# The last gate projection with its last tile in two halves of the tokens

### Which function is being tuned?

```
gate = jax.nn.sigmoid(rmsnorm(x, g_ple[i]) @ w_ple_gate[i])   # 512x1024 @ 1024x1024
x = x + gate * (p[i] @ w_ple_proj[i])
```

### Which lines change?

The first tile of the last chunk (tile 6) is made alone, in 24 matmuls of 512 columns. Then tile 7 is made in two halves of 256 tokens, 24 matmuls each, in two different PSUM banks. The scaling, the sigmoid, the product, the addition and the store of tile 7 are done for each half. The scaling of tile 6 stays where it was in VectorE's order; the additions of tiles 4 and 5, and the product and addition of tile 6, now stand ahead of the scaling of tile 7.

```diff
+HALVES = (slice(0, S // 2), slice(S // 2, S))
...
-            for k in range(KD):
+            for k in range(KD - 1):
                 sp.wait_ge(y_done, k + 1)
                 sp.dma_start(out_view[:, k, :], h[:, k, :]).then_inc(out_done, 16)
-
-            sp.wait_ge(out_done, 16 * KD)
+            for j, half in enumerate(HALVES):
+                sp.wait_ge(y_done, KD + j)
+                sp.dma_start(out_view[:, KD - 1, half], h[:, KD - 1, half]).then_inc(out_done, 16)
+
+            sp.wait_ge(out_done, 16 * (KD + 1))
...
             features_two(c, t, xb_hi, xb_lo, (xh_done, xl_done, X["ple"]), 11)
-            for s in range(2):
-                features((c + s) % 2, c + 2 + s, t + 4 + 2 * s, xb_hi, xb_lo)
+            features(c % 2, c + 2, t + 4, xb_hi, xb_lo)
+            slot = (c + 3) % 2
+            features(slot, c + 3, t + 6, xb_hi, xb_lo, n=1)
+            w_hi, w_lo = (w[slot][:, :].rearrange("p (k m) -> p k m", k=KD)[:, :, P:2 * P] for w in (whi, wlo))
+            for j, half in enumerate(HALVES):
+                bank_ready(t + 7 + j)
+                for k in range(KD):
+                    mm = products(ps[(t + 7 + j) % 4][:, 0:S // 2], w_hi[:, k, :], w_lo[:, k, :],
+                                  xb_hi[:, k, half], xb_lo[:, k, half], k == 0, k == KD - 1)
+                mm.then_inc(tile_done, 1)
...
                     k = 2 * u + a
+                    if k == KD - 1:
+                        break
                     bank_out(t + k)
                     if u:
                         act.wait_ge(gated_done, k - 1)
                     act.activation(silu_t[:, a, :], gate_t[:, a, :], ACT.Sigmoid).then_inc(silu_done, 1)
+            act.wait_ge(gated_done, KD - 2)
+            for j, half in enumerate(HALVES):
+                bank_out(t + KD - 1 + j)
+                act.activation(silu_t[:, 1, half], gate_t[:, 1, half], ACT.Sigmoid).then_inc(silu_done, 1)
...
                     k, tt = 2 * u + a, t + 2 * u + a
+                    if k == KD - 1:
+                        break
                     tile_ready(tt)
...
-            for k in (KD - 2, KD - 1):
-                dve.wait_ge(silu_done, N_SILU + k + 1)
-                dve.tensor_tensor(projected[:, k, :], projected[:, k, :], silu_t[:, k % 2, :], ALU.mult)\
+            k = KD - 2
+            dve.wait_ge(silu_done, N_SILU + k + 1)
+            dve.tensor_tensor(projected[:, k, :], projected[:, k, :], silu_t[:, k % 2, :], ALU.mult)\
+                .then_inc(gated_done, 1)
+            add_gated(k)
+            k = KD - 1
+            for j, half in enumerate(HALVES):
+                tt = t + k + j
+                tile_ready(tt)
+                dve.tensor_tensor(gate_t[:, 1, half], ps[tt % 4][:, 0:S // 2], rstd_f[:, half], ALU.mult)\
+                    .then_inc(bank_free[tt % 4], 1)
+                dve.wait_ge(silu_done, N_SILU + k + j + 1)
+                dve.tensor_tensor(projected[:, k, half], projected[:, k, half], silu_t[:, 1, half], ALU.mult)\
                     .then_inc(gated_done, 1)
-                add_gated(k)
+                dve.wait_ge(gated_done, k + j + 1)
+                dve.tensor_tensor(h[:, k, half], h[:, k, half], projected[:, k, half], ALU.add).then_inc(y_done, 1)
```

### What did one profiled run look like?

The page is one execution under the profiler, slowest core; times in us unless marked ns, Lnnn a source line. Parts: engine busy times, 40 slices in busy tenths (PEclk is TensorE's granted clock), DMA queues, the critical chain, the costliest instruction groups (busy, mean ns, idle before and its releaser), DMA issues.

```text
span 1876.1 us, 22760 instructions
## 1 busy us (share of the span) xinstructions
PE 1837.0 (98%) x8694; PEld 1500.8 (80%) x8694; DVE 915.3 (49%) x1132; ACT 613.2 (33%) x886; POOL 540.4 (29%) x344
## 2 busy tenths in 40 slices
PE   8999999999999999999999999999998999999997
PEld 7897788888888876788888888777776788888876
DVE  6746753333335765553333335497655432333356
ACT  4236632122223335422222124234344232222252
POOL 1210355141325530153224145231123220211232
PEclk9999999999999999999999999999999999999999
DMA  5534332232222224225222322311122222222231
GB/s 175 147 108 103 92 112 90 92 111 90 92 107 92 90 96 137 92 90 131 106 90 90 112 90 89 118 68 68 45 79 90 86 93 90 101 100 90 94 110 66
DMA packets 40558, 183.94 MB, mean 98 GB/s; under 512 B 5512, under 2 KB 12200, under 8 KB 21416
## 3 DMA queue, kind: packets, MB, share of 16 engines
q1 hardware_dynamic: 38224, 179.26, 28.3%
q10 hardware_dynamic: 2264, 3.72, 1.0%
HBM read 161.99 MB, written 3.67 MB: 88 GB/s over the span
## 4 chain that ended last, share of the span: by engine, by line
PE 86%; DVE 7%; ACT 2%; issue 2%; POOL 2%; DMA 1%; SPq 0%; DVEq 0%; ACTq 0%; POOLq 0%
PE ps L495 23%; PE ps L497 22%; PE ps L496 22%; PE ps L545 3%; PE ps L535 3%; PE ps L534 3%; PE ps L701 1%; PE ps L892 1%; PE ps L910 1%; PE ps L815 1%; PE ps L805 1%; POOL rstd_t L2098 1%; DVE ssq L1457 1%; DVE wlo L1445 1%; PE ps L608 1%
## 5 line engine op out<-in xcount | busy, mean ns | idle before, releaser
L1445 DVE TENSOR_TENSOR wlo<-raw,whi 128x2048 fp32r<-128x2048 f32 x142 | 350.9, 2471 | 323.3 <-ACT whi L1003 322.6
L1003 ACT ACTIVATE whi<-raw 128x2048 fp32r<-128x2048 f32 x149 | 284.3, 1908 | 375.8 <-PE ps L497 267.1
L495 PE MATMUL ps<-xb,whi 128*128 128x512 f32 x992 | 387.9, 391 | 4.7 <-DVE up_t L2025 1.7
L497 PE MATMUL ps<-xb,wlo 128*128 128x512 f32 x992 | 386.1, 389 | 0.0
L496 PE MATMUL ps<-xb,whi 128*128 128x512 f32 x992 | 386.0, 389 | 0.0
L495 PE MATMUL ps<-xa_hi,whi 128*128 128x512 f32 x788 | 308.3, 391 | 0.8 <-DVE wlo L1445 0.8
L497 PE MATMUL ps<-xa_hi,wlo 128*128 128x512 f32 x788 | 307.1, 390 | 0.0
L496 PE MATMUL ps<-xa_lo,whi 128*128 128x512 f32 x788 | 307.1, 390 | 0.0
L495 PEld LDWEIGHTS ps<-xb,whi 128*128 128x128 f32 x992 | 186.2, 188 | 45.8 <-issue 5.5
L497 PEld LDWEIGHTS ps<-xb,wlo 128*128 128x128 f32 x992 | 186.2, 188 | 38.9
L496 PEld LDWEIGHTS ps<-xb,whi 128*128 128x128 f32 x992 | 186.3, 188 | 38.4 <-issue 0.2
(11 more groups left out here) (318 smaller groups left out, 2534.1 us busy)
## 6 DMA issues: line engine op xcount, KB each, us to landing
raw<-wst SPq DMA_DIRECT2D x149, 1024.0 KB, 4.8
stage<-qk_split SPq DMA_DIRECT2D x64, 128.0 KB, 2.4
h<-xT ACTq DMA_DIRECT2D x4, 512.0 KB, 8.0
stage_k_lo<-qk_split SPq DMA_DIRECT2D x32, 64.0 KB, 2.0
mla_qn<-q_nope SPq DMA_DIRECT2D x8, 256.0 KB, 2.7
mla_v<-v_tok SPq DMA_DIRECT2D x8, 256.0 KB, 2.7
outT<-h SPq DMA_DIRECT2D x8, 256.0 KB, 2.0
bias_scratch<-bias_rows ACTq DMA_DIRECT2D x1, 1536.0 KB
```

The source lines that it names most:

```text
L495: pe.matmul(out, lhs_hi, rhs_hi, start=first, stop=False)
L497: return pe.matmul(out, lhs_lo, rhs_hi, start=False, stop=last)
L1003: act.activation(whi[slot][:, :], raw[slot][:, :], ACT.Copy).then_inc(whi_done, 1)
L1445: dve.tensor_tensor(wlo[slot][:, :], raw[slot][:, :], whi[slot][:, :].bitcast(F32), ALU.subtract).then_inc(wlo_done, 1)
```

### How fast was the old version?

| | |
|---|---|
| median of three runs | 1877.88 us (1877.08 to 1878.16) |
| the profiled execution's own time | 1877.93 us |
| its span | 1876.1 us |
| TensorE busy | 1837.0 us (98%), 8694 matmuls |
| VectorE busy | 915.3 us (49%) |
| ScalarE busy | 613.2 us (33%) |
| GpSimd busy | 540.4 us (29%) |
| mean granted clock of TensorE | 0.996 |
| stores of `outT` | 8 of 256 KB, 2.0 us each from issue to landing |

### Faster or slower?

The edit hardly moved the run time (-0.13%).

The changed kernel took 1875.28 us in the median of 22 runs (1872.63 to 1877.12), the kernel before 1877.41 us in 22 (1875.66 to 1879.04). The ratio is 0.9987, with a 95% interval of 0.9981 to 0.9993: faster, by 1.3 to 3.6 us. The two profiled executions differ by 2.6 us of span, 1876.1 against 1873.5.

What follows compares the result with a forecast made beforehand. TensorE was taken to bound the last 20 us, followed by a tail on one engine. Adding 0.32 us of matmuls and cutting the tail from 4.58 to 1.80 gave -2.46: 1877.88 becomes 1875.4 us, range 1874.3 to 1876.8.

Steps and rivals of the forecast that it cites:

- VectorE's older work: Last chunk: tile 6's scaling, sigmoid, product, addition and two older additions, some 3.4 us, fit while TensorE still runs.
- 48 matmuls of 256 columns: Tile 7 on TensorE: 48 x 0.12 = 5.76 us against 24 x 0.227 = 5.44, so TensorE ends 0.32 us later.
- The prediction's way to a slower kernel: Tile 7's short matmuls: weight loads of 0.19 us bound them, adding 3.7 us; tail returns 2.8, for about 1878.8.
- 4.58 to 1.80: Work behind the last matmul: only tile 7's second half remains, 1.8 us in all where 4.58 us stood before.
- three VectorE steps of 0.425 us: Behind the last matmul, second half of tile 7: VectorE steps timed as 128x256 additions and products take elsewhere.
- The sigmoid: Behind the last matmul, second half of tile 7: one sigmoid of about 0.4 us.
- the mis-sized term: The last store, at the end of the span: half as large, but counted as unchanged from 2.4 us.
- -2.46 was forecast: Sum for the whole change: +0.32 - (4.58 - 1.80) = -2.46 us, that is 0.13%.

Runs made afterwards that it cites:

- VectorE's order alone: From the kernel before: additions of tiles 4 and 5 put ahead of the scaling of tiles 6 and 7, TensorE's order untouched; 1877.25 us, ratio 0.9995.

### Why was the prediction right, and which of its terms was not?

**The main cause.** The kernel got faster by 2.1 us between the medians (1877.41 and 1875.28) and by about 2.4 by the ratio (0.9987, 0.9981 to 0.9993), mostly because VectorE's older work no longer stands behind the last matmul. Before, the tail, from the end of the last matmul to the end of the last addition, took 4.58 us; with the change it takes 1.82. Where tile 6 was made alone and tile 7 stayed whole, the stretch from the start of the last chunk to the end of the program was already 1.76 us shorter, of the 2.76 of the whole change.

**How much of the hit is luck.** The forecast of 1875.4 us lies 0.1 us from the measured median, and that closeness is luck. It was worked out from 1877.88, the median of three runs, which lies 0.47 above that of 22, and single executions of the kernel before lie up to 3.4 us apart. The times alone bound the gain only to 1.3 to 3.6 us; what bears the mechanism out is the traces.

**TensorE pays 0.3 us.** The prediction reckoned that 48 matmuls of 256 columns, one every 0.12 us, add 0.32 us over 24 of 512, one every 0.227. The trace has one every 0.120, and the last chunk takes 11.35 us from its first matmul to the end of the last, where it took 11.05: 0.30 more. The prediction's way to a slower kernel, that weight loads of 0.19 us each set the pace, did not come true: the loads are that long here too, and the matmuls still start every 0.120 us, so the loads overlap. The Trainium skill, "TensorE: Matmul & The Clock Gate", section "Back-to-back issue gap", gives N / 2.4 + 2.5 ns for the isolated gap at the full clock, by which I estimate 109 ns for 256 columns and 216 for 512. The traces show 120 and 227 in a row of many, some 11 ns more at both sizes. For a stream of weight loads and matmuls, which this is, the same section has about 131 ns at 512 columns. The trace does not agree, and its 227 ns decide.

**The tail loses 2.76 us.** The prediction said 4.58 to 1.80, and it became 1.82. It reckoned with three VectorE steps of 0.425 us, after additions of 128x256 elsewhere, and they took 0.42 to 0.43. The sigmoid took 0.42 us where 0.4 was reckoned, a figure for which it gave no row. Halving the columns takes only 0.27 of 0.69 us off a VectorE step. The Trainium skill, "VectorE: DVE Perf Modes", section "The TRN2 errata — SBUF-src ops pay a fixed extra latency per instruction", has (N + 151) / 0.96 ns for an fp32 addition of two tensors, measured there at 512 elements (691 ns) and 2048. By that rule I estimate 424 ns for 256 columns. The trace agrees: the two additions of 128x256 took 424 ns in the mean, and the 128x512 scalings 692.

**The older work fits ahead of the last half.** It was forecast that what VectorE still owes for tiles 4, 5 and 6 and for the first half would be done before TensorE ends. It was done 0.73 us before. The halves' part of the gain hangs on that margin: with tile 6 and the first half of tile 7 made together, VectorE scaled the last half 1.70 us after the last matmul was out, the tail grew to 3.48 us, and the gain over the kernel before shrank to 0.99 us.

**The store was the mis-sized term.** The prediction counted the last store, half as large, as unchanged, and gave no reason. It landed in 1.7 us where one of 256 KB took 2.0, and with one store of 256 KB put back in the changed kernel, the stretch from the last addition to the end went from 2.1 back to 2.4 us. This makes the sum of the trace -2.76 us (+0.30, -2.76, -0.30), where -2.46 was forecast. The Trainium skill, "DMA: Bandwidth & Descriptors", section "Anatomy of one DMA — SWDGE (gpsimd) path", fits DMAs that GpSimd issues with a fixed 2.0 us plus bytes over 436,000 per us, by which I estimate a difference of 0.30 us between 128 and 256 KB. The difference agrees with the trace; the totals of that fit, 2.3 and 2.6 us, do not, and the measured 1.7 and 2.0 decide.

**What the parts were worth.** From the start of the last chunk to the end: VectorE's order alone -1.10 us; tile 6 alone with it -1.76; the halves on top of both -2.46; the smaller store on top of that -2.76. The parts are not independent. The halves gained nothing where tile 6 was not complete early, -0.99 against -1.10 for the order alone, which is the same within 0.1 us. Each figure is from one execution, but the stretches that a change leaves alone repeat: from the start of the last chunk to the end of the last matmul it is 11.05, 11.04 and 11.05 us in the three kernels with whole tiles, and 11.35 twice with tile 7 in halves behind tile 6.

**What stays open.** The times alone order these kernels only roughly. The mean of the whole change lies 2.4 us under that of the kernel before, with one store for tile 7 it is 2.4, with tile 6 alone 1.8, with tile 6 and the first half together 1.3 and with VectorE's order alone 0.7. That fits the traces but for the last two, which change places. A mean of 11 such times is good to some 0.6 us (they scatter by about 1 us), so the sizes of the parts come from the traces, one execution each. Other cuts of tile 7, unequal or finer, were not tried.

### What carries over to other kernels?

Where one engine runs without a break to the end, count what the others still owe when its last instruction is out. Here an item that could be done earlier was worth its own length, as far as it lay behind that instruction, less what it was covering (a sigmoid of 0.63 us). Cutting the last piece paid only where the follower had caught up by the time the last part came; and a half costs more than half (0.42 against 0.69 us on VectorE, 0.120 against 0.227 us for a matmul). A gain of 2.8 us in 1877 is read from a fixed point near the end of the trace, not from a handful of times.

### What did the runs show of the hardware that was not expected?

The last chunk started between 1855.74 and 1858.75 us in the six traces, in code that is the same up to there. All of that spread is there by the first attention matmul on `v_tok`. In the changed kernel:

```profile
L716 PE MATMUL ps<-v_tok,pT x160: 275/275/328, 167.2 to 221.6; 128*128 128x128 f32 x80, 128*128 x80
```

and in the kernel with tile 6 and the first half of tile 7 together:

```profile
L716 PE MATMUL ps<-v_tok,pT x160: 275/275/328, 164.6 to 219.3; 128*128 128x128 f32 x80, 128*128 x80
```

It starts at 167.2 in one and 164.6 in the other, and the last chunk follows 1691.0 and 1691.1 us later. Two stretches make these 2.6 us. The windows of the same two kernels (us, TensorE busy, its granted clock, share of the DMA engines, GB/s) show the first from 20 to 40 us:

```profile
20.00:40.00 20.00, 17.20 (x70) 0.83 0.33 121
```

```profile
20.00:40.00 20.00, 17.18 (x76) 0.91 0.34 117
```

A mean of 0.83 between the two levels of 1.2 and 2.4 GHz is 6.8 us of the 20 at the lower one, and 0.91 is 3.6 us; the difference of 3.2 us at half speed is 1.6 us of work. TensorE was idle for 2.8 us of these 20 in both, in one pause from about 24.5 us in which it waited for VectorE, and the clock was 1.00 from 20 to 25 us. The distance is then 1.6 us: the first matmul of 256 columns on `wlo` and `xa_hi` starts at 105.7 and at 104.1. The second stretch is from 160 to 164 us:

```profile
160.00:164.00 4.00, 3.84 (x18) 0.57 0.64 144
```

```profile
160.00:164.00 4.00, 3.81 (x25) 1.00 0.66 150
```

In both, TensorE had just waited 1.8 us for VectorE, until 160.1 us in the first and 158.6 in the second, yet the clock fell in the first alone; in the second it is 1.00 from 156 us on. When that wait ends the two are 1.5 us apart (first matmul on `ident` and `probs` at 160.1 and 158.6), and at the first one on `v_tok` 2.6. So the spread between these two executions, which was there long before the changed lines ran, is nearly as large as the whole gain of the change. What decides whether the clock falls after such a pause, and for how long, was not traced.
